# Hybrid decoder step: the decode state of the SSD branch, from the scan into the projection

## The chip, the cores and the metric

The program runs on one core of a Trainium2 chip. The metric is the device time of one execution in microseconds (us). The engines are PE (TensorE matmuls; PEld are its weight loads), DVE (VectorE), ACT (ScalarE), POOL (GpSimd) and SP, which issues most DMAs. L264 is line 264 of the kernel before.

## The reference, cut to what matters

One layer is run for a prompt (512 positions) and for 8 single decode tokens ("samples"); all 520 columns share the projection. The branch in question is a Mamba-2 SSD branch:

```
z, xBC, dt = split(rmsnorm(x) @ w_in)                 # z: 2048, xBC: 2048 + 4*128 + 4*128
x, B, C    = silu(causal_dwconv(xBC))                 # width 4; B, C: 4 groups of 128
dt         = softplus(dt + bias);  a = -exp(a_log)    # 32 heads of 64 channels, 8 heads to a group
h_t        = exp(dt_t * a) * h_(t-1) + dt_t * x_t * B_t^T      # h: heads x 64 x 128
y_t        = h_t @ C_t + d * x_t
out        = rmsnorm(y * silu(z)) @ w_ssd_o
```

For the prompt the recurrence is evaluated in 4 chunks of 128 positions for each of 4 groups. For each of the 8 samples it is one step: the old state (32 heads x 64 x 128, 1 MB) is read, decayed, gets an outer product added, is multiplied with C, and is written out.

## The kernel before, in words

Values are laid out with channels on the 128 partitions and the 520 columns along the free axis. A weight tile (1024 x 128 values, 512 KB) is loaded by SP, ACT makes its rounded high part (L231, into `ring`), POOL the low part (L254), and PE takes 48 matmuls of 260 columns for it (L264): high times high, high times low, low times high. Weight and result buffers are double, so ACT and POOL prepare the tile after next as soon as PE has left its slot.

`project_ssd` runs 42 weight tiles: two with dt and the gates, then 16 z tiles, then 24 tiles of x, B, C. A z tile costs ACT one SiLU from PSUM into `zt`. An x tile costs ACT a copy into `pad` and a SiLU behind the convolution, which DVE computes tile by tile (L584 to L596, chiefly the three passes of L589). `StepSizes` makes the step sizes of all heads. Its DVE part `dve_all` is one dependent chain of small operations that starts as soon as dt is out of PSUM (L648), and so runs beside the z tiles. It meets PE in `pe_rows` (behind z tile 4) and `pe_sums` (behind z tile 6), which wait for `ready`, and ACT in `act_b`, `act_c`, `act_d`, each with a table load. All engines meet at the end of the block.

`scan` has 16 turns (4 groups x 4 chunks). In a turn PE waits for the weighted mask product `m` of this turn (`ready`, L974), makes the fronts of the next turn (`pcb`, `pbc`, `px`), turns y of the last turn (L886), makes the new state part (L899) and the part from the old state (L902), waits for `gained` and makes the diagonal part (L908). ACT makes the decays (L931), POOL the copies for the turn after next, the scaling of the state (L837) and the gating (L855). DVE runs in the order `step`, `add_dx` (L1007), `read_state`, `weigh` (L971 to L974), `take_in` (L1019 to L1026). `step` and `read_state` are the sample state: each turn handles half of one sample's state (512 KB) as [channels, state] through DVE (L983, L994, L998), ACT (L940), PE (`rows_of_sample`, L880) and POOL (diagonals, L820), loaded and stored by SP. The block behind the scan is `merge_ssd`.

## Time and profile before

| what | us |
|---|---|
| median of 3 runs (1986.03 to 1988.69) | 1987.25 |
| profiled execution, its own time | 1988.79 |
| its span, first to last instruction | 1986.8 |
| PE busy (89% of the span) | 1775.4 |
| DVE busy (48%) | 947.3 |
| ACT busy (34%) | 673.7 |
| POOL busy (33%) | 650.1 |

The mean granted PE clock is 0.931 of full speed. "Busy" is the union of an engine's instructions; PE's includes overlapped instructions once. In the timeline a row starts with its start and its length in us; several like instructions are merged into one row ("x48" counts them), and a bracket tells how long the engine was idle before and what released it.

### The profile page before, as it was taken

The numbers are of one execution on the slowest core, as the hardware profiler recorded it, in microseconds if no ns is written. First come the engines' busy times: TensorE is split into PE (matmuls) and PEld (weight loads), VectorE is DVE, ScalarE is ACT, GpSimd is POOL, SyncE is SP. The second block draws the span as 40 slices with busy tenths as digits, with TensorE's granted clock in tenths as the row PEclk, the third lists the DMA queues.
The fourth block names the chain that finished last, engine by engine and source line by source line (L and its number), as shares of the span: only waits on it lengthen the run. The fifth ranks groups of instructions, "written<-read, shape, count | busy, mean of one in ns | idle before, by whom it ended". The sixth has DMA issues, their size and how long they took to land. (4 is left out here: it accounts for less than half of the span.)

```text
span 1986.8 us, 35065 instructions
## 1 busy us (share of the span) xinstructions
PE 1775.4 (89%) x13286; PEld 1600.0 (81%) x13286; DVE 947.3 (48%) x1598; ACT 673.7 (34%) x1336; POOL 650.1 (33%) x382
## 2 busy tenths in 40 slices
PE   6999977888799799879997795997998899999999
PEld 6999975565799799646665695996888799999999
DVE  5308886878631254237773212433223068788400
ACT  4443323433431232135551223315332233333221
POOL 2334332433334233114441242001233224444343
PEclk9999996867899899879998898999998999999999
DMA  4232212221322333212003221552533222222233
GB/s 134 74 95 85 84 42 104 96 84 54 117 85 84 124 101 123 88 39 90 1 0 112 80 87 61 159 180 106 213 109 115 76 73 86 94 94 86 80 90 118
DMA packets 58067, 185.03 MB, mean 93 GB/s; under 512 B 6694, under 2 KB 19366, under 8 KB 54566
## 3 DMA queue, kind: packets, MB, share of 16 engines
q1 hardware_dynamic: 56822, 181.91, 27.8%
q10 hardware_dynamic: 1168, 2.08, 0.3%
q8 instruction: 50, 0.82, 0.2%
q14 instruction: 27, 0.22, 0.0%
HBM read 166.08 MB, written 22.07 MB: 95 GB/s over the span
## 5 line engine op out<-in xcount | busy, mean ns | idle before, releaser
L254 POOL TENSOR_TENSOR mm_ring<-mm_raw,mm_ring 128x1024 fp32r<-128x1024 f32 x94 | 228.9, 2438 | 538.7 <-ACT mm_ring L231 367.3
L264 PE MATMUL up_pp<-h,mm_ring 128*128 128x260 f32 x2016 | 244.0, 284 | 3.0 <-POOL mm_ring L254 3.0
L264 PEld LDWEIGHTS up_pp<-h,mm_ring 128*128 128x128 f32 x2016 | 243.8, 189 | 3.2 <-ACT up_conv_s L2787 3.2
L264 PE MATMUL ssd_pp<-h,ssd_ring 128*128 128x260 f32 x1920 | 236.8, 285 | 9.2 <-POOL ssd_ring L254 9.2
L264 PEld LDWEIGHTS ssd_pp<-h,ssd_ring 128*128 128x128 f32 x1920 | 233.5, 190 | 12.2 <-issue 8.9
L231 ACT CAST mm_ring<-mm_raw 128x1024 fp32r<-128x1024 f32 x106 | 111.0, 1049 | 350.9 <-PE up_pp L264 239.0
L264 PE MATMUL up_pp<-act_t,mm_ring 128*128 128x260 f32 x1344 | 166.8, 286 | 7.1 <-POOL mm_ring L254 7.1
L264 PEld LDWEIGHTS up_pp<-act_t,mm_ring 128*128 128x128 f32 x1344 | 165.3, 192 | 7.8 <-issue 7.5
L254 POOL TENSOR_TENSOR ssd_ring<-mixed,ssd_ring 128x1024 fp32r<-128x1024 f32 x42 | 104.6, 2492 | 178.6 <-ACT ssd_ring L231 162.5
L264 PE MATMUL nq_pp<-h,nq_ring 128*128 128x260 f32 x960 | 122.2, 288 | 10.5 <-POOL nq_ring L254 10.5
L264 PEld LDWEIGHTS nq_pp<-h,nq_ring 128*128 128x128 f32 x960 | 119.2, 192 | 11.4 <-issue 10.6
L1732 POOL TENSOR_TENSOR ap_pr<-ap_pr,ap_den 128x1024 f32<-128x1024 f32 (+2 forms) x48 | 76.2, 1608 | 89.6 <-DVE ap_den L1886 89.6
L589 DVE SCALAR_TENSOR_TENSOR ssd_acc<-ssd_pad,c_rest,ssd_acc 128x512 f32<-128x512 f32 x72 | 92.0, 1277 | 12.1 <-DVE ssd_prod L585 3.4
L264 PE MATMUL ms_po<-ms_split,ms_ring 128*128 128x260 f32 x768 | 93.8, 285 | 2.9 <-DVE ms_split L1171 2.9
L264 PEld LDWEIGHTS ms_po<-ms_split,ms_ring 128*128 128x128 f32 x768 | 93.6, 191 | 3.3 <-POOL ms_ring L254 3.3
L254 POOL TENSOR_TENSOR ms_ring<-ms_raw,ms_ring 128x1024 fp32r<-128x1024 f32 x24 | 59.4, 2476 | 88.1 <-ACT ms_ring L231 82.2
L1982 ACT ACTIVATE ap_pr<-ap_pss,ap_nb 128x512 f32<-128x512 f32 (+3 forms) x128 | 66.2, 533 | 46.2 <-DVE ap_nb L1873 46.2
L254 POOL TENSOR_TENSOR nq_ring<-nq_raw,nq_ring 128x1024 fp32r<-128x1024 f32 x20 | 47.7, 2390 | 101.1 <-ACT nq_ring L231 85.4
L254 POOL TENSOR_TENSOR mn_ring<-mn_raw,mn_ring 128x1024 fp32r<-128x1024 f32 x16 | 38.7, 2420 | 109.6 <-ACT mn_ring L228 58.9
L2852 DVE SCALAR_TENSOR_TENSOR up_acc<-up_pad,c_rest,up_acc 128x512 f32<-128x512 f32 x88 | 66.1, 751 | 12.0 <-DVE up_prod L2848 3.0
L231 ACT CAST ssd_ring<-mixed 128x1024 fp32r<-128x1024 f32 x40 | 41.6, 1041 | 64.5 <-PE ssd_pp L264 59.6
L2846 DVE TENSOR_SCALAR up_acc<-up_pad,c_rest 128x512 f32<-128x512 f32 x44 | 59.2, 1347 | 6.7 <-ACT up_conv_s L2787 6.7
(431 smaller groups left out, 3108.1 us busy)
## 6 DMA issues: line engine op xcount, KB each, us to landing
mm_raw<-in_w_up SPq DMA_DIRECT2D x44, 512.0 KB, 3.6
mixed<-in_w_ssd SPq DMA_DIRECT2D x42, 512.0 KB, 3.6
mem_ring<-in_mem_kv SPq DMA_DIRECT2D x16, 1024.0 KB, 6.4
ms_raw<-in_w_ssd_merge SPq DMA_DIRECT2D x24, 512.0 KB, 3.6
mm_raw<-in_w_mkv_qm SPq DMA_DIRECT2D x24, 512.0 KB, 3.5
nq_raw<-in_w_qk SPq DMA_DIRECT2D x20, 512.0 KB, 3.6
mixed<-in_ssd_state SPq DMA_DIRECT2D x16, 512.0 KB, 3.6
out_s_ssd<-mixed SPq DMA_DIRECT2D x16, 512.0 KB, 2.6
```

Of the source, the lines that this page charges most:

```text
L231: act.copy(self.ring[:, b % 2, 0], self.raw[:, b % 2]).then_inc(self.high, 1)
L254: pool.tensor_tensor(self.ring[:, u, 1], self.raw[:, u], self.ring[:, u, 0].bitcast(F32), ALU.subtract).then_inc(self.low, 1)
L264: last = pe.matmul(out(n), self.ring[:, b % 2, wn, k], x[:, xn, chunk + k, part], start=start and k == 0 and wn + xn == 0, stop=stop and k ...
L589: o(dve.scalar_tensor_tensor(out=acc[:, u, PROMPT], in0=pad[:, u, k:k + SEQ], scalar=wt[:, k:k + 1], in1=acc[:, u, PROMPT], op0=ALU.mult, ...
L1732: pool.tensor_tensor(blk, blk, den[:, i, :, bs[0]:bs[-1] + 1].unsqueeze(3).broadcast_to([P, 2, len(bs), w]), ALU.mult).then_inc(scaled, 1)
L1982: ins = act.activation(pr[:, h, b, OFF[i]:OFF[i + 1]], of_scores(ch, j)[:, h, m, :], ACT.Exp, scale=-1.0, bias=nb[:, i, h, b:b + 1], accum ...
L2846: o(dve.tensor_scalar(acc[:, u, m, PROMPT], pad[:, u, m, 0:SEQ], tap(0), tap(FCONV), ALU.mult, ALU.add))
L2852: o(dve.scalar_tensor_tensor(out=acc[:, u, m, PROMPT], in0=pad[:, u, m, k:k + SEQ], scalar=tap(k), in1=acc[:, u, m, PROMPT], op0=ALU.mult, ...
```

## The change

The tiles of x, B, C now come right behind the first two tiles, and the 16 z tiles last. `dve_all` stands behind the last convolution on DVE; `pe_rows` stands behind z tile 4 (t == 3) on PE, `pe_sums` behind t == 4, and `act_b`, `act_c`, `act_d` on ACT behind the SiLU of t == 1, 3, 5. The sample state leaves the scan altogether. Its layout in memory is now [state row on 128 partitions, 2048 channels]. After t == 5 PE turns the samples' x, B and the decays (`set_up`). Then 16 pieces (half a sample each, [128, 1024], 512 KB) are worked between half z tiles: DVE multiplies a piece by its decay, PE makes the outer products of 8 rows by 512 columns into `total` (`outer`), DVE adds them, and after each second piece PE multiplies C by the whole sample's state into `yb` (`read_state`). Behind the last z tile y is copied out, turned by 16 small matmuls and merged into `zt`. The state goes through 4 slots; loads and stores stand on SP between the weight loads.

The diff, cut to its core:

```diff
...
-    nz, nx = DI // 2, XBC // 2
-    first_x = 1 + nz
-    turns = first_x + nx
+def project_ssd(nc, d, c, tiles_of_c, h, zt, xbct, dt_raw, gates_raw, w, results, scratch, spare):
+    nx = XBC // 2
+    first_x = 1
+    first_z = first_x + nx
+    PIECES_S = 2 * DEC
+    HALF_S = D_INNER // 2
+    START = 6
+    POINTS = 2 * (DI - START) - 1
...
+        own = s.sb("ss_state", [P, 2, HALF_S])
+        x4, y4 = steps.zone[:, 0, 0:512], steps.zone[:, 1, 0:512]
...
+            v = -(-p * PIECES_S // POINTS)
+            return v if v < PIECES_S and v * POINTS // PIECES_S == p else None
...
+            def store_state(v):
+                sp.wait_ge(s_added, v + 1)
+                sp.dma_start(of_state("out_s_ssd", v), slot(v)).then_inc(s_stored[v % 4], 16)
+                if 1 <= v and v + 3 < PIECES_S:
+                    sp.wait_ge(s_stored[(v - 1) % 4], 16 * ((v - 1) // 4 + 1))
+                    sp.wait_ge(s_read, (v - 1) // 2 + 1)
+                    load_state(v + 3)
+            load_state(0)
+            load_state(1)
+            stored_now = 0
+            for t in range(DI):
+                q = 2 * first_z + t
+                sp.wait_ge(w.low, q - 1)
+                w.load_piece(sp, first_z + t // 2, t % 2)
+                if t == START + 1:
+                    sp.wait_ge(steps.pe_order, 3)
+                    load_state(2)
+                    load_state(3)
+                while t > START + 1 and stored_now * POINTS // PIECES_S // 2 + START + 3 <= t:
+                    store_state(stored_now)
+                    stored_now += 1
...
-            some(1, 3)
-            steps.pe_rows(pe)
-            some(3, 4)
-            steps.pe_sums(pe)
-            some(4, turns)
...
+            def half_tile(t, second):
+                u, q = t % 2, 2 * first_z + t
+                if not second:
+                    pe.wait_ge(evacuated, q + 1)
+                    pe.wait_ge(w.low, q + 1)
...
+            def set_up():
+                pe.wait_ge(s_ready, 2)
+                for k in range(DI):
+                    g, rows = k // (DI // GROUPS), slice(32 * (k // (DI // GROUPS)), 32 * (k // (DI // GROUPS)) + DEC)
+                    pe.matmul(tr[rows, (k % (DI // GROUPS)) * P:(k % (DI // GROUPS) + 1) * P], xdt_s[:, k, :], ident[:],
+                              start=True, stop=True)
+                for g in range(GROUPS):
+                    pe.matmul(total[32 * g:32 * g + DEC, 0, 0:P], xbct[:, DI + g, SAMPLE], ident[:], start=True, stop=True)
+                pe.matmul(total[:, 1, 0:SSD_HEADS * DEC], c["ones"][0:SSD_HEADS, :],
+                          dsel.rearrange("p a b -> p (a b)"), start=True, stop=True).then_inc(s_turned, 1)
...
+                for m in range(2):
+                    rows = slice(32 * (2 * half + m), 32 * (2 * half + m) + DEC)
+                    mm = pe.matmul(total[:, m, :], btm[rows, q % 2, :], x4[rows, :], start=True, stop=True)
+                mm.then_inc(s_outer, 1)
...
+                pe.wait_ge(s_added, 2 * q + 2)
+                for g in range(GROUPS):
+                    mm = pe.matmul(yb[32 * g:32 * g + DEC, :], cd[:, g, q * DEC:(q + 1) * DEC],
+                                   slot(2 * q + g // 2)[:, (g % 2) * 512:(g % 2 + 1) * 512], start=False,
+                                   stop=q == DEC - 1, skip_group_check=True)
+                mm.then_inc(s_read, 1)
...
+            for t in range(DI):
+                for second in range(2):
+                    half_tile(t, second)
+                    if second and t == 3:
+                        steps.pe_rows(pe)
+                    if second and t == 4:
+                        steps.pe_sums(pe)
+                    if second and t == 5:
+                        set_up()
+                    p = 2 * (t - START) + second - 1
+                    v = piece_at(p) if p >= 0 else None
+                    if v is not None:
+                        if v and v % 2 == 0:
+                            read_state(v // 2 - 1)
+                        outer(v)
+            read_state(DEC - 1)
+            pe.wait_ge(s_rows, 1)
+            for k in range(DI):
+                g = k // (DI // GROUPS)
+                rows = slice(32 * g, 32 * g + DEC)
+                mm = pe.matmul(back[g][:, (k % (DI // GROUPS)) * DEC:(k % (DI // GROUPS) + 1) * DEC], y4[rows, (k % (DI // GROUPS)) * P:(k % (DI // GROUPS) + 1) * P],
+                               ident[rows, rows], start=True, stop=True)
+            mm.then_inc(s_y, 1)
...
+            for t in range(DI):
+                w.write_ahead(act, first_z + t // 2, t % 2, t // 2 == DI // 2 - 1)
+                w.finished(act, first_z + t // 2, t % 2)
+                act.activation(halves(zt[:, t, :]), pp[:, t % 2, :, 0:HALF], ACT.Silu).then_inc(evacuated, 1)
+                if t == 0:
+                    silu(XBC - 1, 1)
+                    act.wait_ge(cd_zeroed, 1)
+                    act.wait_ge(silu_done, XBC)
+                    act.copy(cd[:].rearrange("p g (s x) -> p g s x", s=DEC)[:, :, :, 0],
+                             xbct[:, DI + GROUPS:XBC, SAMPLE]).then_inc(cd_ready, 1)
+                if t == 1:
+                    steps.act_b(act)
+                if t == 3:
+                    steps.act_c(act)
+                if t == 5:
+                    steps.act_d(act)
...
-            dve.wait_ge(evacuated, 3)
-            steps.dve_all(dve)
...
+            steps.dve_all(dve)
+            dve.wait_ge(silu_done, XBC)
+            dve.memset(tr[:], 0.0)
+            dve.memset(total[:, 0, 0:P], 0.0)
+            dve.memset(yb[:], 0.0).then_inc(s_ready, 1)
...
+            dve.tensor_tensor(xdt_s[:], xbct[:, 0:DI, SAMPLE], dxs[:, :, 0, :], ALU.mult).then_inc(s_ready, 1)
...
+            dve.tensor_copy(x4, tr[:]).then_inc(s_taken, 1)
...
+            def decay(v):
+                heads = slice((v % 2) * SSD_HEADS // 2, (v % 2 + 1) * SSD_HEADS // 2)
+                st = slot(v).rearrange("p (a b) -> p a b", b=HEAD_P)
+                dve.wait_ge(s_landed[v % 4], 16 * (v // 4 + 1))
+                dve.tensor_tensor(st, st, dab[:, heads, v // 2].unsqueeze(2).broadcast_to([P, SSD_HEADS // 2, HEAD_P]),
+                                  ALU.mult).then_inc(s_decayed, 1)
+            def add(v):
+                st = slot(v).rearrange("p (a b) -> p a b", a=2)
+                dve.wait_ge(s_decayed, v + 1)
+                dve.wait_ge(s_outer, v + 1)
+                dve.tensor_tensor(st, st, total[:], ALU.add).then_inc(s_added, 1)
...
+            for v in range(PIECES_S):
+                if v + 1 < PIECES_S:
+                    decay(v + 1)
+                add(v)
+                if v % 2 and v // 2 + 2 < DEC:
+                    mask(v // 2 + 2)
+            dve.wait_ge(s_read, DEC)
+            dve.tensor_copy(y4, yb[:]).then_inc(s_rows, 1)
+            dve.wait_ge(s_y, 1)
+            o.settle()
+            for g in range(GROUPS):
+                part = xd[:, g * (DI // GROUPS):(g + 1) * (DI // GROUPS), :].rearrange("p a b -> p (a b)")
+                o(dve.tensor_tensor(part, part, back[g][:, 0:DI // GROUPS * DEC], ALU.add))
+            o.settle()
+            dve.wait_ge(evacuated, 2 + 2 * first_z + DI)
+            dve.tensor_tensor(zt[:, :, SAMPLE], zt[:, :, SAMPLE], xd[:], ALU.mult)
...
-                    if not (last and k == TT - 1):
-                        pe.wait_ge(read_out, v + 1)
-                        rows_of_sample(*on(g, k, 1))
...
-            def outers(g, k, first=False):
-                v = g * TT + k
-                act.wait_ge(on_rows, v + 1)
-                if not first:
-                    act.wait_ge(stepped, v)
-                for n in range(HC):
-                    ins = act.activation(xb[:, n, :], pbs[:, 0, n // (HC // G2)], ACT.Copy,
-                                         scale=xdt_s[:, (k % 2) * HC + n, bass.ds(g * 2 + k // 2, 1)])
-                ins.then_inc(outer, 1)
...
-            def step(g, k):
-                v = g * TT + k
-                dve.wait_ge(outer, v + 1)
-                dve.wait_ge(landed[k], 16 * (g + 1))
-                for n in range(HC):
-                    ins = dve.scalar_tensor_tensor(out=ring[:, k, n, :], in0=ring[:, k, n, :],
-                                                   scalar=dxs[:, (k % 2) * HC + n, 1, bass.ds(g * 2 + k // 2, 1)],
-                                                   in1=xb[:, n, :], op0=ALU.mult, op1=ALU.add)
-                ins.then_inc(stepped, 1)
...
-                for n in range(G2):
-                    ins = dve.tensor_tensor(hc[:, n * per:(n + 1) * per], ring[:, k, n * per:(n + 1) * per],
-                                            pbs[:, 1, n].unsqueeze(1).broadcast_to([P, per, STATE]), ALU.mult)
-                ins.then_inc(read_out, 1)
-                dve.wait_ge(read_out, v + 1)
-                o(dve.tensor_reduce(at(y_s, g * 2 + k // 2)[:, (k % 2) * HC:(k % 2 + 1) * HC], hc[:], AX_X, ALU.add))
...
-                    step(g, k)
...
-                    read_state(g, k)
...
-        "w_ssd": tiles(np.concatenate([first, wz, wxbc], axis=1)),
+        "w_ssd": tiles(np.concatenate([first, wxbc, wz], axis=1)),
```

## Rows read from the trace of the kernel before

**Rows 1.** Windows: length, busy PE, PEld, DVE, ACT, POOL, clock, DMA share, GB/s.

```profile
39.85:141.40 101.55, 101.55 (x820) 101.04 (x821) 26.87 (x30) 48.70 (x53) 38.67 (x16) 0.97 0.29 84
141.40:289.80 148.40, 142.16 (x1154) 139.22 (x1152) 117.64 (x176) 48.96 (x91) 58.29 (x23) 1.00 0.26 77
289.80:302.70 12.90, 0.00 (x0) 0.00 (x0) 6.94 (x17) 2.46 (x5) 0.00 (x0) 0.67 0.09 33
302.70:504.10 201.40, 167.15 (x680) 115.57 (x680) 162.52 (x336) 74.12 (x275) 74.79 (x112) 0.74 0.24 89
```

**Rows 2.** Timeline of PE in the projection (start us, us, instructions).

```profile
39.85 23.32 PE L264 MATMUL ssd_pp<-h,ssd_ring 128*128 128x260 f32 x192 [2.98 <-POOL ssd_ring L254]
...
76.91 5.05 PE L728 MATMUL nx_total<-dt_both,mixed 32*128 32x16 f32 x32
...
81.89 111.61 PE L264 MATMUL ssd_pp<-h,ssd_ring 128*128 128x260 f32 x912
```

**Rows 3.** Timeline of DVE and ACT at the step sizes.

```profile
37.91 2.08 DVE L648 TENSOR_SCALAR dt_t<-dt_raw,c_rest 32x520 f32<-32x520 f32 x1 [4.76 <-ACT dt_raw L512]
...
62.10 0.16 DVE L666 COPY dt_both<-dt_dts 32x8 f32<-32x8 f32 x1
...
95.50 1.05 ACT L231 CAST ssd_ring<-mixed 128x1024 fp32r<-128x1024 f32 x1 [2.80 <-PE ssd_pp L264]
...
99.07 0.29 DVE L680 TENSOR_TENSOR t_wend<-dt_dend,t_dtr 128x128 f32<-128x128 f32 x1 [17.85 <-ACT dt_dend L703]
```

**Rows 4.** Timeline of x tiles: POOL and DVE together, then the last convolution alone.

```profile
254.90 4.44 DVE L589 SCALAR_TENSOR_TENSOR ssd_acc<-ssd_pad,c_rest,ssd_acc 128x512 f32<-128x512 f32 x3 [0.26 <-DVE ssd_prod L585]
...
255.23 2.65 POOL L254 TENSOR_TENSOR ssd_ring<-mixed,ssd_ring 128x1024 fp32r<-128x1024 f32 x1 [3.91 <-ACT ssd_ring L231]
...
295.60 2.54 DVE L589 SCALAR_TENSOR_TENSOR ssd_acc<-ssd_pad,c_rest,ssd_acc 128x512 f32<-128x512 f32 x3
```

**Rows 5.** Timeline of PE: products in scan, attention and memory branch.

```profile
330.60 1.02 PE L899 MATMUL sc_pst<-sc_xend,sc_br 128*128 128x512 f32 x2
...
875.31 2.06 PE L1772 MATMUL ap_pss<-qk,ap_qs 64*128 64x512 f32 x4
...
1381.40 1.91 PE L2459 MATMUL mb_banks<-mem_ring,mb_qd 128*8 128x256 f32 x32
...
1383.25 5.99 PE L264 MATMUL mb_banks<-h,mm_ring 128*128 128x260 f32 x48
```

**Rows 6.** Costliest groups, 300 to 503 us: three DVE groups of the sample state.

```profile
L983 DVE SCALAR_TENSOR_TENSOR mixed<-mixed,dxs,sc_xb 128x128 f32<-128x128 f32 x128 | 36.7, 357 | 5.3 <-ACT sc_xb L940 5.2
...
L994 DVE TENSOR_TENSOR sc_hc<-mixed,sc_pbs 128x512 f32<-128x512 f32 x32 | 20.4, 679 | 0.0
...
L998 DVE TENSOR_REDUCE sc_y_s<-sc_hc 128x8 f32<-128x1024 f32 (+1 forms) x16 | 19.5, 1220 | 1.5 <-DVE sc_hc L994 0.3
```

**Rows 7.** Timeline of one turn of the scan with PE at full clock.

```profile
468.63 0.49 PE L865 MATMUL sc_pcb<-sc_bc 128*128 128x128 f32 x2 [1.43 <-DVE sc_m L974]
...
472.13 1.12 DVE L1007 SCALAR_TENSOR_TENSOR sc_yx<-xbct,c_rest,sc_pyd 128x128 f32<-128x128 f32 x4 [0.26 <-PE sc_pyd L886]
...
473.89 1.04 POOL L837 TENSOR_TENSOR sc_state<-sc_state,t_cdec 128x512 f32<-128x512 f32 x1 [6.15 <-PE sc_pyo L902]
...
476.94 1.21 DVE L974 TENSOR_TENSOR sc_m<-sc_seg,sc_pcb 128x1024 f32<-128x1024 f32 x1
```

**Rows 8.** The source line that makes m (min/median/max ns, first and last start).

```profile
L974 DVE TENSOR_TENSOR sc_m<-sc_seg,sc_pcb x16: 1208/1209/1222, 313.5 to 489.0; 128x1024 f32<-128x1024 f32 x16
```

**Rows 9.** Windows of 4 us in the scan (columns as in rows 1).

```profile
422.00:426.00 4.00, 4.00 (x16) 3.33 (x16) 2.19 (x8) 1.11 (x5) 0.00 (x0) 0.50 0.01 3
...
430.00:434.00 4.00, 2.05 (x11) 1.01 (x9) 3.81 (x6) 2.17 (x8) 3.37 (x6) 1.00 0.55 201
...
434.00:438.00 4.00, 4.00 (x17) 3.33 (x16) 2.99 (x10) 0.18 (x2) 0.00 (x0) 0.51 0.16 61
```

**Rows 10.** Timeline of DVE at the start of the block behind the scan.

```profile
504.17 0.06 DVE L1166 MEMSET zr<- 1x1 f32 x1 [0.79 <-PEq L748]
```

More of the change, by code:

```diff
@@ L440, in project_ssd, with piece_at @@
         dve_order, stored, silu_done = s.sem("ssd_dve"), s.sem("ssd_stored"), s.sem("ssd_silu_done")
+        s_landed, s_stored = [s.sem(f"ss_landed{u}") for u in range(4)], [s.sem(f"ss_stored{u}") for u in range(4)]
+        cd_zeroed, cd_ready, s_ready, s_turned, s_taken, s_masked, s_decayed, s_outer, s_added, s_read, s_rows, s_y = (
+            s.sem("ss_" + v) for v in ("cd_zeroed", "cd_ready", "ready", "turned", "taken", "masked", "decayed", "outer",
+                                       "added", "read", "rows", "y"))
         block = ctx.enter_context(nc.Block())
+        def piece_at(p):
+            v = -(-p * PIECES_S // POINTS)
+            return v if v < PIECES_S and v * POINTS // PIECES_S == p else None
         @block.sync
@@ L466, in _ @@
         def _(pe):
-            def some(first, stop):
-                with pe.Fori(first, stop) as i:
-                    for u in range(2):
-                        pe.wait_ge(evacuated, i * 2 + (u + 1))
-                        w.multiply(pe, i, u, lambda n: pp[:, u, n, 0:HALF], h, 0, HALF_PARTS)
+            ident = c["ident"]
             pe.wait_ge(first_landed, 16)
@@ L480, in _ @@
             pe.wait_ge(rest_landed, 16)
-            some(1, 3)
-            steps.pe_rows(pe)
-            some(3, 4)
-            steps.pe_sums(pe)
-            some(4, turns)
+            with pe.Fori(first_x, first_z) as i:
+                for u in range(2):
+                    pe.wait_ge(evacuated, i * 2 + (u + 1))
+                    w.multiply(pe, i, u, lambda n: pp[:, u, n, 0:HALF], h, 0, HALF_PARTS)
+            def half_tile(t, second):
[3 more added lines that the diff above has]
+                    pe.wait_ge(w.low, q + 1)
+                for k in range(KC // 2 * second, KC // 2 * (second + 1)):
+                    for wn, xn in ((0, 0), (0, 1), (1, 0)):
+                        for n, part in enumerate(HALF_PARTS):
+                            mm = pe.matmul(pp[:, u, n, 0:HALF], w.ring[:, u, wn, k], h[:, xn, k, part],
+                                           start=k == 0 and wn + xn == 0, stop=k == KC - 1 and wn == 1)
+                if second:
+                    mm.then_inc(w.used, 1)
@@ L512, in _ @@
                 act.copy(halves(dst[:]), pp[0:rows, u, :, 0:HALF]).then_inc(evacuated, 1)
-            def some_z(first, stop):
-                with act.Fori(first, stop) as i:
-                    for u in range(2):
-                        w.write_ahead(act, i, u, False)
-                        w.finished(act, i, u)
-                        act.activation(halves(at(zt, (i - 1) * 2 + u)), pp[:, u, :, 0:HALF], ACT.Silu).then_inc(
-                            evacuated, 1)
-            steps.act_b(act)
-            some_z(1, 3)
-            steps.act_c(act)
-            some_z(3, 5)
-            steps.act_d(act)
-            some_z(5, first_x)
             act.wait_ge(state_landed, 16)
@@ L532, in silu, with turn @@
                 act.activation(at(xbct, t), acc[:, u, :], ACT.Silu).then_inc(silu_done, 1)
[L534 removed]
+            def turn(i, first=False):
                 for u in range(2):
                     t = (i - first_x) * 2 + u
[L537 removed]
+                    w.write_ahead(act, i, u, False)
                     w.finished(act, i, u)
@@ L544, in turn @@
                         silu(t - 1, 1 - u)
-            turn(first_x, False, first=True)
-            tile_loop(act, first_x + 1, turns, turn)
-            silu(XBC - 1, 1)
+            turn(first_x, first=True)
+            with act.Fori(first_x + 1, first_z) as i:
+                turn(i)
+            for t in range(DI):
[14 more added lines that the diff above has]
+                    steps.act_d(act)
         @block.vector
```

154 lines of the change are left out of this document (69 added, 85 removed).

## The prediction

> **What bounds the kernel now.** I read the page first (PE is busy 89% of the span), then windows cut at the borders of the two stages that the change touches. In the projection's z tiles PE has no idle time: 101.55 of 101.55 us, 16 tiles and the two interludes. Its x tiles take 148.4 us for 24, 6.18 each against 23.32/4 = 5.83 for a z tile, and then comes a gap of 12.9 us without a matmul, in which the last convolutions and the end of the block run [rows 1, 2]. The scan takes 201.4 us at a mean clock of 0.74; there DVE (162.5 us) and PE (167.2 us) are both below the span, so a chain through both sets the pace, not one engine [rows 1]. One turn shows it [rows 7]: a front starts at 468.63, the next waits for the m that ends at 478.15, so a turn at full clock takes some 9.6 us. Within it, fronts and turning of y end at 472.1, then DVE does add_dx, both products and the sum of read_state, the weighing, m. The mean turn is longer, 175.5/15 = 11.7 us from m to m [rows 8], because PE's clock falls to half in most turns: from 430 to 434 us PE is busy only 2.05 us of 4, and in the next 4 us the clock is 0.51 [rows 9].
>
> **The projection.** I count S, from the end of the last x tile to the start of the scan. Before, 12.9 us of gap stand there, and the z part with its 101.55 us stands ahead of the x tiles, 114.5 in all. The x tiles themselves keep their 148.4 us. S is made of:
>
> *z tiles 1 to 4, 26 us.* The convolution lags PE, and before it had POOL for itself at the end: three passes took 2.54 us. With POOL writing the next tile's low part they take 4.44 [rows 4]. Now z tiles follow, POOL works on, and the last two convolutions stay at the x pace of some 6.4 us, so ACT's SiLUs and casts hold the first z tiles: the last convolution ends 15 us after the last x tile instead of 9, and z tile 4 ends at 26, not at 4 x 5.83 = 23.3. (The Trainium skill, SBUF — State Buffer, "SBUF: two separate sides", says that a GpSimd instruction holds the port pair that it shares with VectorE to its end, an exclusive lock. By that rule the delay is there as I count it; without it the last convolution would end 6 us sooner and S would be some 5 us less. The trace agrees, with 4.44 against 2.54 us.)
>
> *First stall, 11 us.* `dve_all` now starts behind the last convolution, at 15.4. From its first instruction to `ready` it took 37.91 to 62.26 = 24.4 us [rows 3]; two of POOL's spells, which lengthen a row of DVE by 2 us each [rows 4], fall away, and ACT's part comes a little later: 21.5. So `ready` comes at 37, and PE stands in `pe_rows` from 26 to 37. ACT stands in `act_c` behind it, hence no further casts, hence POOL too; they have two tiles ready, which covers what follows. Before, the same wait was nothing, since the chain ran under four z tiles. This is the step on which most depends: cover gone, 11 us; between 8 (no POOL spell in the chain) and 14 (the chain at 24.4).
>
> *z tiles 5 and 6 with the interludes, 22.6.* `pe_rows` 0.8. After the stall the clock is low; a tile behind an interlude took some 7.6 us (the stretch from 81.89 has 19 tiles in 111.61 us, 5.87 each where 5.77 is the usual pitch: 1.9 us too many, and its first tile has them). Twice 7.6, and `pe_sums` 6.6 (5.05 of it in one row [rows 2]). S is 59.6 here.
>
> *Second stall, 6.7 us.* `act_d` needs z tile 6 finished. Before, from ACT's cast at such a tile end (95.50) to DVE's next step of the chain (99.07) were 3.6 us [rows 3]. Then DVE copies dxs, clears three PSUM areas and makes two small products, 3.1 us by 0.68 us for 512 columns. PE waits for all of it in `set_up`. Between 5 and 9. S = 66.3.
>
> *set_up, 8.5 us.* 21 products, 20 with 128 columns. The nearest row is two records, one product of 128 columns, 0.49 us with its tail at full clock [rows 7]; behind one another some 0.24 a product, twice that at half clock, where PE will be after the stall. 20 x 0.24 = 4.8 is the lower bound, 9.6 the upper. I take 8.5. S = 74.8.
>
> *z tiles 7 to 16, 58.3.* Nothing new beside the pieces: 10 x 5.83. S = 133.1.
>
> *The pieces, 27.* An outer pair has two products of 512 columns in different row strips; attention's two products of 64 rows and 512 columns in two strips took 2.06 us at half clock, so 1.05 at full: 16 x 1.05 = 16.8. A read has four products in four column strips; the memory branch's 16 such products of 256 columns took 1381.40 to 1383.25, 1.85 us, so four of 512 columns 0.93; I take 1.0: 8.0. One product of 512 columns alone lasts 1.02 us [rows 5], so without overlap the two would be 2.04 and 4.08: upper bounds. 0.1 us for each of 24 changes: 2.4. (The Trainium skill, TensorEngine Tiling (Array Packing), "Key Properties", says that changing the tiling mode drains TensorE. That speaks against products scattered between half tiles, and gives no figure. The trace shows the next weight tile's first matmul right behind the memory branch's 16 products, so the 2.4 us may well be too much; by the rule alone they would be too little.) DVE has 1.25 us for each decay and each add (m, 1024 columns: 1.21 [rows 7]), 5.3 us a tile with the masks and at most 2.1 of POOL's lock, against PE's 8 to 9 us: hidden. The loads: 32 transfers of 512 KB leave the scan (where they were hidden: DMA share 0.24) and stand on SP between the weight loads. Behind each odd store SP waits for a read of PE, with the next weight load queued behind it; that load then comes in the tile before the one before it is cast, some 4 us after it could, with 8 to 9 us a tile to land in: hidden, and ACT, POOL and PE wait for it only if a tile is under 6 us. S = 160.1.
>
> *The tail, 8.6.* y copied out 0.7, 16 products like the 5.05 us row, four small adds 0.8, the last product 0.3, 0.8 for the engines' steps, 0.8 at the border of blocks, for which DVE was idle 0.79 [rows 10]. S = 168.7. ACT's last SiLU and SP's last stores end under it.
>
> So the scan starts 168.7 - 114.5 = 54.2 us later.
>
> **The scan.** Taken off DVE per turn: (36.7 + 20.4 + 19.5)/16 = 4.8 us [rows 6]; off ACT 2.2, off PE a product of 1 to 2 us, off POOL two diagonals of 0.6. What counts is the chain: front and y turned 3.5 us after m, add_dx 1.12, two weighings 1.3, m 1.21: 7.2 with steps. read_state's 2.5 (and its wait of 0.3) leave it; step never was on it at full clock. Next is POOL: its scaling starts 5.3 us after the front (473.89 - 468.63), takes 1.04, and its copies 1.1 before the front after next may start: 7.4 [rows 7]. In each third turn of the first three groups POOL also makes the selector (1.9 us): 9.4. PE itself needs 6.8 at full clock, but 12.8 at half.
>
> The clock decides. Before, a stretch with PE busy some 2 us in 4 is followed by half clock (1.2 of 2.4 GHz), though PE is then busy throughout [rows 9]; it comes back mostly within the turn, near the state products. Now the holes are 0.6 us in an ordinary turn and 2.4 in the three with the selector. I count 10 turns of 7.5, 3 of 9.4 with 3.5 us of low clock behind each, and the first two at half clock as they were before (9 and 11): 133.7, against 175.5 from the first m (started at 313.5) to the last (at 489.0) [rows 8]. That is -41.8. The end of the last turn loses one step and the samples' merge: -1.7. Bounds: all turns but three at 7.5 with no low clock, 118 (-57); all PE-bound at half clock, 15 x 12.8 = 192 (+17).
>
> **Sum.** +54.2 - 43.5 = +10.7 us on the profiled execution, 1988.8 to 1999.5. That execution lies 1.5 us above the median of the three runs, so on the median: 1987.25 + 10.7 = 1998.
>
> **The rivals.**
> 1. *Faster (ends on the other side): the scan's clock never falls.* One mechanism: with holes of 0.6 us PE stays at full clock, even over the selector's 2.4 us. For it: a whole turn runs at full clock behind a hole of 1.4 us [rows 7]. Against: 2.4 us is more than that. Turns 118, so -59.2 for the scan and -5.0 in all, 1982; with set_up at its lower bound (-3.7) 1979. The old time is reached at a mean turn of 8.2 us, 4 us less at 7.9.
> 2. *No difference within 4 us:* stalls at their lower bounds (-5) and a mean turn of 8.6: 1988.
> 3. *Products in strips do not overlap*: 16 x 1.0 + 8 x 3.1 = +40, 2038; only the outer pairs fail to: +16, 2014. Against: both rows above.
> 4. *The scan is bound by PE at half clock*: 192 instead of 133.7, 2056. For it: from 422 to 426 us PE is busy throughout and the clock stays 0.50 [rows 9]. Against: it is back at full by the end of such turns. The Trainium skill (TensorE: Matmul & The Clock Gate, "Part 4: PE-mode transpose") says that transposes do not count as activity for the clock; a turn keeps its eight and loses a dense product, and by that rule it goes this way.
> 5. *The sample state is hidden wholly, as said of it*: no stalls, as if dve_all kept its cover: -18, 1980. The order of the program speaks against it.
>
> **Chances.** The forecast (+4 to +22) 0.55; rival 1 with 5: 0.2; rival 2: 0.13; rival 3: 0.08; rival 4: 0.04. The measurement can tell some 0.2%, 4 us. Faster 0.2, same 0.15, slower 0.65. Leaving rival 4, the no-overlap end of 3, and the far end of 1 out: 1978 to 2020; the forecast's own range is 1991 to 2009.
>
> **What would show it.** Right: PE idle about 11 us behind the fourth z tile, released by DVE's copy of dts, and 7 behind the sixth; outer and read rows of about 1 us; PE's tiles 7 to 16 without idle before them; a scan of about 158 us at a clock over 0.8, fronts released by POOL's copies as often as by m. Wrong: an outer pair of 2 us; DVE's decay waiting for a DMA; z tiles waiting for POOL or for a weight load late on SP; a scan with the clock as before.

## The result, and the profile after

The kernel after takes 1991.43 us (median of 20 runs, 1985.34 to 1998.26) against 1986.64 us before (20 runs, 1983.28 to 1992.95): ratio 1.0024, 95% interval 1.0014 to 1.0034, so +4.8 us. The forecast was +10.7: the sign came out and the path is the one foretold, but the way to the start of the scan was priced too dear. The profiled execution doesn't show the loss: its span is 1986.4 us against 1986.8. Its own time, 1988.17, is 3.3 below the median, that of the profile of before 2.2 above. All ratios below are to the kernel before. Now and then an execution runs some per cent longer at a lower clock; the one of these among the experiments' own runs (2088.16 us, in e3_cover) is left out of its median.

Windows of the kernel after, cut at the first z tile, the start of the scan, the two stages inside, and the end of the scan (columns as in [rows 1]):

```profile
39.04:186.10 147.06, 141.76 (x1152) 139.16 (x1153) 118.30 (x172) 49.75 (x91) 58.95 (x24) 1.00 0.29 93
186.10:344.07 157.97, 138.95 (x1022) 114.14 (x1022) 83.93 (x106) 35.74 (x48) 37.26 (x15) 0.94 0.45 150
...
253.00:339.60 86.60, 85.74 (x609) 64.32 (x608) 47.09 (x43) 14.99 (x19) 20.10 (x8) 1.00 0.63 212
339.60:344.10 4.50, 2.54 (x36) 2.38 (x32) 1.46 (x6) 0.03 (x1) 0.01 (x1) 1.00 0.01 4
344.10:503.50 159.40, 130.88 (x648) 96.92 (x648) 84.17 (x158) 39.84 (x148) 56.30 (x80) 0.81 0.02 7
```

The scan took 201.4 us at clock 0.74 [rows 1] and takes 159.1 at 0.81 (the window runs 0.3 us past its end at 503.2). It starts at 344.07 where it started at 302.70, 41.4 us later. What leaves the scan comes back as 43.5 us between the last x tile and the scan (157.97 against 101.55 + 12.90).

PE's timeline in that stretch, with the waits that end its idle time:

```profile
205.38 5.99 PE L551 MATMUL ssd_pp<-h,ssd_ring 128*128 128x260 f32 x48 [0.53 <-POOL ssd_ring L254]
220.01 1.06 PE L889 MATMUL ssd_tr<-c_rest,dt_zone 32*128 32x32 f32 x8 [8.64 <-DVE dt_both L844]
221.00 7.82 PE L551 MATMUL ssd_pp<-h,ssd_ring 128*128 128x260 f32 x48
...
230.21 3.74 PE L906 MATMUL nx_total<-dt_both,mixed 32*128 32x16 f32 x32
233.88 7.57 PE L551 MATMUL ssd_pp<-h,ssd_ring 128*128 128x260 f32 x48
247.75 3.69 PE L560 MATMUL ssd_tr<-c_rest,ss_xdt 128*8 128x128 f32 x29 [6.30 <-DVE ss_xdt L732]
...
253.01 6.03 PE L551 MATMUL ssd_pp<-h,ssd_ring 128*128 128x260 f32 x48
258.97 1.13 PE L576 MATMUL nx_total<-dt_zone,ss_btm 8*128 8x512 f32 x4
260.03 3.13 PE L551 MATMUL ssd_pp<-h,ssd_ring 128*128 128x260 f32 x24
263.08 1.13 PE L576 MATMUL nx_total<-dt_zone,ss_btm 8*128 8x512 f32 x4
264.14 3.17 PE L551 MATMUL ssd_pp<-h,ssd_ring 128*128 128x260 f32 x24
267.24 1.04 PE L584 MATMUL ssd_yb<-ss_state,ss_cd 128*8 128x512 f32 x8
268.22 1.13 PE L576 MATMUL nx_total<-dt_zone,ss_btm 8*128 8x512 f32 x4
...
282.51 0.70 PE L576 MATMUL nx_total<-dt_zone,ss_btm 8*128 8x512 f32 x2 [0.86 <-DVE ss_state L757]
...
340.48 0.72 PE L609 MATMUL ssd_tr<-c_rest,dt_zone 8*128 8x8 f32 x5 [0.81 <-DVE dt_zone L769]
```

Both forecast stalls are there, behind the fourth and behind the sixth z tile, each released by DVE as foretold. Read the pieces by their starts: an outer pair 258.97 to 260.03, 1.06 us; a half tile 260.03 to 263.08, 3.05; a read 267.24 to 268.22, 0.98. In all the pieces PE waits once, 0.86 us, for DVE's add.

DVE's chain under the first stall (first and last row and two between), the passes of the x tiles' last convolution ahead of it, and the start of the block behind the scan:

```profile
195.52 4.64 DVE L714 SCALAR_TENSOR_TENSOR ssd_acc<-ssd_pad,c_rest,ssd_acc 128x512 f32<-128x512 f32 x3
...
200.88 0.48 DVE L826 TENSOR_SCALAR dt_zone<-dt_raw,c_rest 32x520 f32<-32x520 f32 x1
...
205.25 0.42 DVE L832 TENSOR_SCALAR dt_zone<-dt_zone 32x520 f32<-32x520 f32 x1 [3.11 <-ACT dt_zone L869]
...
218.56 0.69 DVE L842 SCALAR_TENSOR_TENSOR dt_zone<-dt_zone 32x520 f32<-32x520 f32 x1
...
219.80 0.16 DVE L844 COPY dt_both<-dt_zone 32x8 f32<-32x8 f32 x1
...
503.21 0.06 DVE L1244 MEMSET zr<- 1x1 f32 x1 [2.55 <-PEq L924]
```

The last convolution's three passes take 4.64 us where the last one of before took 2.54 [rows 4]: z tiles now follow, and POOL goes on. `dve_all` runs 200.88 to 219.96, 19.1 us; before it took 24.4 [rows 3]. The two rows of before that answer to L832 and L842:

```profile
43.51 0.42 DVE L654 TENSOR_SCALAR dt_p<-dt_e 32x520 f32<-32x520 f32 x1 [0.64 <-ACT dt_e L691]
...
58.78 2.78 DVE L664 SCALAR_TENSOR_TENSOR dt_dts<-dt_p,dt_t 32x520 f32<-32x520 f32 x1
```

Four rows of the chain were so lengthened before, beside POOL's low part (L648 2.08 us, L649 2.78, L656 2.59, L664 2.78), and none is now (0.48, 0.69, 0.69, 0.69): 7.7 us less. DVE's wait for ACT's exponential is 2.5 us longer, 3.11 against 0.64, since ACT first has a SiLU of the last x tile, a cast, a SiLU of a z tile and a table load to do.

The source line that makes m, and PE's waits in the scan (us in total, times, longest):

```profile
L1105 DVE TENSOR_TENSOR sc_m<-sc_seg,sc_pcb x16: 1207/1209/1222, 354.8 to 489.9; 128x1024 f32<-128x1024 f32 x16
```

```profile
PE sc_pcb L1018 <- POOL sc_xs L974: 14.1, 8, 4.1
PE sc_pcb L1018 <- DVE sc_m L1105: 5.6, 5, 3.7
```

From the first m to the last 135.1 us, 9.0 a turn, where it was 175.5 and 11.7 [rows 8]. Behind the first front, fronts waited mostly for m before (19.9 us in 11 waits, POOL 3.0 in 2). Now, without the 4.15 us of the first front, they wait 9.9 us in 7 waits for POOL's copies and 5.6 in 5 for m. The dearest turns have the selector in POOL's queue. One of them, POOL and PE together:

```profile
454.98 1.04 POOL L992 TENSOR_TENSOR sc_state<-sc_state,t_cdec  x1 [5.80 <-PE sc_pyo L1050]
455.98 1.89 POOL L977 TENSOR_TENSOR sc_sel<-c_first,c_rest 64x1024 fp32r<-64x1024 f32 x1
457.82 0.28 POOL L972 COPY sc_bc<-xbct 128x128 f32 x1
...
459.02 0.48 PE L1018 MATMUL sc_pcb<-sc_bc 128*128 128x128 f32 x2 [2.50 <-POOL sc_xs L974]
```

### The profile page after: what moved, and what is told of

The parts are those of the page before. It is cut to its first block and busy times, and to the rows that moved or that the text cites. A ratio compares the mean times of both kernels' runs of the same rounds, so it can differ in the third digit from the quotient of the medians.

```text
span 1986.4 us, 34750 instructions
## 1 busy us (share of the span) xinstructions
PE 1776.1 (89%) x13456; PEld 1593.9 (80%) x13456; DVE 917.9 (46%) x1473; ACT 624.4 (31%) x1198; POOL 630.1 (32%) x351
## 3 DMA queue, kind: packets, MB, share of 16 engines
q10 hardware_dynamic: 1168, 2.08, 0.3%
## 5 line engine op out<-in xcount | busy, mean ns | idle before, releaser
L264 PE MATMUL ssd_pp<-h,ssd_ring 128*128 128x260 f32 x1152 | 141.8, 284 | 8.0 <-POOL ssd_ring L254 8.0
L264 PE MATMUL nq_pp<-h,nq_ring 128*128 128x260 f32 x960 | 122.1, 288 | 10.5 <-POOL nq_ring L254 10.5
L264 PEld LDWEIGHTS nq_pp<-h,nq_ring 128*128 128x128 f32 x960 | 119.1, 192 | 11.4 <-issue 10.7
L551 PE MATMUL ssd_pp<-h,ssd_ring 128*128 128x260 f32 x768 | 101.5, 292 | 1.6 <-POOL ssd_ring L254 1.6
L714 DVE SCALAR_TENSOR_TENSOR ssd_acc<-ssd_pad,c_rest,ssd_acc 128x512 f32<-128x512 f32 x72 | 97.9, 1360 | 10.5 <-DVE ssd_prod L710 0.3
L254 POOL TENSOR_TENSOR nq_ring<-nq_raw,nq_ring 128x1024 fp32r<-128x1024 f32 x20 | 47.8, 2391 | 101.0 <-ACT nq_ring L231 85.3
```

Of the source, the lines that this page charges most:

```text
L254: pool.tensor_tensor(self.ring[:, u, 1], self.raw[:, u], self.ring[:, u, 0].bitcast(F32), ALU.subtract).then_inc(self.low, 1)
L264: last = pe.matmul(out(n), self.ring[:, b % 2, wn, k], x[:, xn, chunk + k, part], start=start and k == 0 and wn + xn == 0, stop=stop and k ...
L551: mm = pe.matmul(pp[:, u, n, 0:HALF], w.ring[:, u, wn, k], h[:, xn, k, part], start=k == 0 and wn + xn == 0, stop=k == KC - 1 and wn == 1)
L714: o(dve.scalar_tensor_tensor(out=acc[:, u, PROMPT], in0=pad[:, u, k:k + SEQ], scalar=wt[:, k:k + 1], in1=acc[:, u, PROMPT], op0=ALU.mult, ...
```

## The experiments

**What the state costs in either place** (e1_before_no_state, e2_after_no_state). First the kernel before without its sample state: the passes over it leave the scan's turns, on every engine.

```diff
 # turn k of the scan, DVE, PE, ACT, POOL
-                    step(g, k)
-                    read_state(g, k)
-                        rows_of_sample(*on(g, k, 1))
-                        outers(*on(g, k, 1))
-                        diagonals(*on(g, k, 2))
```

> The kernel before with the whole sample state left out of the scan (its loads, stores, diagonals, broadcast products, outer products, step and read of DVE; the samples' y keeps only the d*x part, the state output is not written). Theory (the chain front, turning of y, add_dx, weighing, m sets the turn; POOL's selector adds 2 us in three turns): the scan becomes as long as the scan after the change, 159 us instead of 201, so about 1944 us, 42 under before. Rival (PE at half clock bounds the turns): at most 15 us under before. Rival (part of the scan's gain came from the DMAs or from the other order of tiles): clearly less than 42.

Measured: 1947.57 us, ratio 0.9808 (0.9793 to 0.9822), 39 under before. Its scan takes 158.2 us (303.87 to 462.03) at clock 0.82, that of the kernel after 159.1 at 0.81: what the change gains in the scan is, as far as single profiles can tell, the state's leaving it and nothing of the other order of tiles. Then the kernel after without its `set_up`, pieces and tail, and without the state's transfers:

```diff
-                    if second and t == 5:
-                        set_up()
...
-                        outer(v)
-            read_state(DEC - 1)
```

> The changed kernel with the sample state left out of the projection (set_up, outer, read_state, the products that turn y back, DVE's decays, adds and masks, loads and stores of the state; the samples' y keeps only d*x, the state output is not written). The order of tiles and interludes stays. Theory by the terms of the trace after: second stall 6.3, set_up 5.3, 24 product groups 26.5, tail 3.6, and 1 to 2 us of low clock go: 42 us under the changed kernel, about 1949. Against the kernel before without the state it keeps what the order alone costs: first stall 8.6 + slower z tiles 2.3 + clock 2 - part of the gap: +5. Rival (the pieces slow the z tiles by more than their own time, through DMA or the port shared by DVE and POOL): more than 50 under the changed kernel.

Measured: 1948.48 us, ratio 0.9823 (0.9809 to 0.9837), 43 under after. So the two orders of the tiles, without the state, are 0.9 us apart, which their intervals don't part; the +5 expected for the order is not there. The state costs 39 us in the scan and 43 between the z tiles. Moving it to TensorE did not make it cheaper: PE has no slack there, so nearly every microsecond of its pieces (28.7 us) and of the second stall, `set_up` and the tail (16.1) is one of the span, while in the scan much of the state's DVE work (76.6 us in three groups [rows 6]) lay beside PE's.

**More cover for the first stall** (e3_cover). The two interludes one z tile later, the pieces from the eighth tile on.

```diff
-    START = 6
+    START = 7
...
-                    if second and t == 3:
+                    if second and t == 4:
                         steps.pe_rows(pe)
```

> The changed kernel with both interludes, set_up and the start of the pieces one z tile later (START 7, 16 pieces in 17 points). Theory: the first stall (8.6 us) shrinks by a z tile to about 3 and the clock stays up more; nothing else changes: 5 to 6 us under the changed kernel, about 1986, equal to before. Rival (the state's loads are on the edge: DVE already waits 23 us for them, in one place into PE): with denser pieces PE waits for DVE at outer, and half or more of the 5.8 comes back; the time stays within 2 us of the changed kernel.

Measured: 1993.6 us (six executions, 1989.01 to 1997.11), ratio 1.0031 (1.0019 to 1.0043). The kernel after has 1.0024 (1.0014 to 1.0034): no difference can be told. PE's waits between the first z tile and the scan in this run:

```profile
PE ssd_tr L560 <- DVE ss_xdt L732: 6.3, 1, 6.3
PE ssd_tr L889 <- DVE dt_both L844: 5.0, 1, 5.0
...
PE nx_total L576 <- DVE ss_state L757: 0.9, 1, 0.9
...
PE nx_total L576 <- DVE mixed L757: 0.8, 1, 0.8
```

The stall fell from 8.64 to 5.0 us, not to 3: POOL's low part of one more tile now falls on DVE's chain, and one row of it takes 2.72 us again instead of 0.69:

```profile
220.21 2.72 DVE L842 SCALAR_TENSOR_TENSOR dt_zone<-dt_zone 32x520 f32<-32x520 f32 x1
```

The stretch from the first z tile to the scan is 157.9 us, as in the kernel after. The pieces, packed closer, added a wait of 0.8, less than the half of the gain that the rival needs. The two tiles behind the stall took 8.66 and 8.23 us (starts 224.67 and 239.26) instead of 7.82 and 7.57, and `pe_sums`' products 4.61 instead of 3.74, with PE longer at half clock. That is not shown to come from the edit: the same three rows take 8.51, 8.11 and 4.76 us in the profile with the selectors up front and 8.01, 6.04 and 3.74 in the second one of the kernel after, whose z part is not edited, and their stretches are 160.0 and 155.8 us. So the theory of 5 to 6 us fell, the time stayed where the rival had it (2.2 us over after), and what took the 3.6 us of stall back stays open. The scan, which this edit doesn't touch, was 139.4 us from m to m in this profile against 135.1.

**The state's operands first** (e4_early). `wend` and the clearing of `yb` go behind what PE waits for in `set_up`.

```diff
-        dve.wait_ge(exped, 1)
-        do(dve.tensor_tensor(wend[:], dend[:], dtr[:], ALU.mult))
         dve.wait_ge(pe_order, 3)
         do(dve.tensor_copy(dxs...
-            dve.memset(yb[:], 0.0).then_inc(s_ready, 1)
...
+            dve.wait_ge(steps.exped, 1)
+            dve.tensor_tensor(steps.wend[:], steps.dend[:], steps.dtr[:], ALU.mult)
+            dve.memset(yb[:], 0.0)
             dve.wait_ge(s_turned, 1)
```

> The changed kernel with DVE's end of the step sizes turned round: dxs and set_up's operands first, the operation that waits for ACT's act_d (wend) and the clearing of yb behind them. Theory: the second stall (6.3 us) goes to nothing, and set_up runs at full clock (5.3 to about 4.9): 7 us under the changed kernel, about 1984.5. Rival (DVE's wait was not the last one; pex or a DMA is late next): 0 to 3 us.

Measured: 1984.58 us, ratio 0.9994 (0.9982 to 1.0007), 6.9 under the kernel after. PE's timeline at `set_up`:

```profile
237.80 7.76 PE L551 MATMUL ssd_pp<-h,ssd_ring 128*128 128x260 f32 x48
245.49 2.05 PE L560 MATMUL ssd_tr<-c_rest,ss_xdt 128*8 128x128 f32 x29
...
248.64 6.03 PE L551 MATMUL ssd_pp<-h,ssd_ring 128*128 128x260 f32 x48
```

`set_up` follows the tile without idle time and takes 3.15 us instead of 5.26: the clock is full where no stall comes before it. In the kernel after, DVE's `wend` waited in its queue for ACT's exponential (10.5 us of idle in front of it), and the operands stood behind it. PE then waited once less, 6.3 us, and its products were 2.1 us shorter.

**Do products in strips overlap?** (e5_strips_shared) Both outer products in one row strip, all four reads in one column strip.

```diff
-rows = slice(32 * (2 * half + m), 32 * (2 * half + m) + DEC)
+rows = slice(0, DEC)
...
-mm = pe.matmul(yb[32 * g:32 * g + DEC, :], cd
+mm = pe.matmul(yb[0:DEC, :], cd
```

> The kernel after, but both outer products of a piece use the first row strip (rows 0 to 7) and all four C products of a read the first column strip, so that nothing of TensorE can overlap between strips; counts, sizes and order are the same, but the values of the sample state's outer products and y are other ones. My theory (the strips' products run side by side, hence 1.06 us for an outer pair of 512 columns and 1.0 us for a read of four times two): an outer pair takes 1.7 to 2.1 us and a read 3.3 to 4.1 us, in all 16 x 0.8 + 8 x 2.7 = +34 us less a few us of waits that PE had anyway, so about 2024 us. Rival: 1.0 us is what such products cost one behind the other, since few rows or few output rows go faster: then both rows stay as they are and the time is that of the kernel after, 1991.

Measured: 2028.6 us, ratio 1.0215 (1.0197 to 1.0232), 37 over after. PE's timeline:

```profile
259.34 1.98 PE L576 MATMUL nx_total<-dt_zone,ss_btm 8*128 8x512 f32 x4
261.25 3.13 PE L551 MATMUL ssd_pp<-h,ssd_ring 128*128 128x260 f32 x24
...
269.29 3.60 PE L584 MATMUL ssd_yb<-ss_state,ss_cd 128*8 128x512 f32 x8
272.82 1.98 PE L576 MATMUL nx_total<-dt_zone,ss_btm 8*128 8x512 f32 x4
```

From start to start a pair takes 1.91 us and a read 3.53: 16 x 0.85 + 8 x 2.55 = 34 us. So two products in two row strips go 1.8 times as fast as in one, and four in four column strips 3.6 times. The prediction's 1.05 and 1.0 came from rows of other stages and held.

**The selectors up front** (e6_selectors_early). POOL makes all four where it waits for the first front. The edit also writes PE's loop over the groups out, which no run tried by itself.

```diff
-        sel = s.sb("sc_sel", [R, HPG, P], F32R)
+        sel = s.sb("sc_sel", [R, GROUPS, HPG, P], F32R)
...
             copy(0, 1)
+            for n in range(1, GROUPS):
+                select(n)
...
-                    if k == 2 and not last:
-                        pool.wait_ge(fronted, v + 2)
-                        select(g + 1)
```

> The kernel after, but POOL makes all four selectors of the scan up front, into four buffers, instead of one in the third turn of each group. My theory: the three holes of 2.4 us in front of the fronts shrink to the ordinary 0.6 us (-5.5 us in all), and with them the stretches of half clock behind them, so that the scan takes 10 to 14 us less and the mean clock in it rises from 0.81 to 0.88 or more: 1979 us (1977 to 1985), and the spread between executions becomes smaller, since it lies in how long the clock stays at half behind a hole. Against that: POOL is at the beginning of the scan ahead of the first front for 3 x 1.9 us more if the copies of the first turn do not come first. Rival (the low clock has nothing to do with the selector): -2 us at most for three holes that other waits fill, mean clock as before.

Measured: 1977.54 us, ratio 0.9951 (0.9934 to 0.9968), 13.9 under after. Behind the first front, none waits for POOL any more. The clock of its scan is 0.85, not 0.88, and that the spread would shrink is not shown (six executions, 1972.88 to 1984.35). Together with the operands first (e7_early_and_selectors):

> The sample state's operands first (the run e4_early, 7 us under the kernel after) together with the selectors up front. They touch different blocks, so both theories add them: 1984.6 + (e6 - 1991.4). By my theory of the clock in the scan 1972 us (1969 to 1978), which would be under the kernel before by more than 0.5%. Rival (selectors do nothing): 1984.

Measured: 1969.25 us (1965.09 to 1972.81), ratio 0.9917 (0.9901 to 0.9932): under both kernels. The source line of m in this run, and windows of its first 32 us of the scan and the rest; the same windows of the kernel after follow:

```profile
L1110 DVE TENSOR_TENSOR sc_m<-sc_seg,sc_pcb x16: 1207/1209/1221, 346.1 to 465.9; 128x1024 f32<-128x1024 f32 x16
```

```profile
335.35:367.35 32.00, 24.75 (x115) 18.79 (x116) 11.73 (x18) 9.52 (x32) 13.90 (x18) 0.68 0.00 1
367.35:479.20 111.85, 97.00 (x535) 72.36 (x533) 72.39 (x138) 30.10 (x117) 42.53 (x62) 0.91 0.03 10
```

```profile
344.07:376.07 32.00, 25.28 (x85) 18.60 (x85) 9.75 (x15) 9.12 (x30) 5.55 (x11) 0.52 0.00 0
376.07:503.15 127.08, 105.60 (x566) 78.32 (x564) 74.33 (x141) 30.41 (x117) 50.76 (x70) 0.89 0.02 9
```

From m to m 119.8 us, 8.0 a turn, in both runs with this edit so far. The holes alone explain 3 x 1.9 = 5.7 us; the rest is clock. But the 15.3 us between these two profiles mix two things: the first 32 us, where this run got 0.68 and the kernel after 0.52, and the rest.

**The kernel after once more** (e8_after_again), for a second profile.

> The kernel after once more, for a second profile. If the spread between its executions (1985 to 1998) lies in the scan's clock, the stretch from the last x tile to the scan is 158 us again within 1 us, the memory branch and the rest likewise within 2 us, and the scan's length differs by what the whole span differs (129 to 141 us from its first to its last m). If it lies in the projection, the scan is 135 us from m to m again.

Measured: 1992.86 us in one execution, span 1991.1. Its windows of the same kind:

```profile
343.09:375.09 32.00, 24.76 (x115) 18.80 (x116) 11.74 (x19) 9.57 (x33) 8.33 (x15) 0.69 0.00 1
375.09:505.02 129.93, 108.86 (x534) 79.55 (x532) 72.38 (x138) 29.95 (x116) 47.96 (x65) 0.82 0.02 9
```

The same program has its first 32 us at 0.52 once and at 0.69 once: 85 matmul records against 115. So that part is not the selectors' doing. For the rest I compare runs that begin it with the same work left (534 or 535 records): 129.9 us here and 121.7 in the run with the operands first, 113.3 and 111.9 with the selectors up front. With 565 or 566: 127.1 in the kernel after, 119.4 in the run below. By these profiles the selectors are worth some 8 us or more, by the medians 13.9 and 15.3 (1984.58 less 1969.25): more than their holes. The expectation that only the scan varies fell: the scan is 161.9 us here against 159.1, the stretch ahead of it 155.8 against 158.0 (the sixth z tile ran at full clock, 6.04 us), and the 1486 us behind the scan are 2.8 us longer (1991.1 - 505.1 against 1986.4 - 503.2), with no edit at all. Behind the scan the profile of before had 1482.6 us, that of after 1483.2, and those of the other runs 1482.9 to 1489.2.

**The selectors up front in the kernel before** were meant to tell whether this is worth as much without the change. I expected 0 to -4 us. There is no time for it: the three further buffers don't fit beside the ring of the state. Only the trace of before speaks, with PE's waits in its scan:

```profile
PE sc_pcb L865 <- DVE sc_m L974: 19.9, 11, 2.6
...
PE sc_pcb L865 <- POOL sc_xs L809: 3.0, 2, 1.6
```

A front waited for POOL 3.0 us in all, so some 3 us are to be had directly there; what the clock would add stays open. So it isn't known whether the 14 us belong to the change or could have been had without it.

**All three edits** (e10_all_three).

> Early operands and selectors up front (the run e7_early_and_selectors, 1969.3 us) with the cover of e3_cover as well: the two interludes one z tile later, the pieces spread from the eighth tile. In e3_cover the first stall fell from 8.7 to 5.0 us, yet the scan started as late as in the kernel after: the tiles behind the stall took 1.5 us longer and PE waited once more for DVE's add (0.8 us). My theory: the same gives back most of it here, -1 us (1966 to 1971). Rival: the cover failed only because the operands' stall followed it at low clock, and with that stall gone it pays its 3.7 us: 1965.5 or less.

Measured: 1966.9 us (1961.77 to 1975.7), ratio 0.9896 (0.9878 to 0.9915). PE's waits between the first z tile and the scan:

```profile
PE ssd_tr L894 <- DVE dt_both L851: 5.0, 1, 5.0
...
PE nx_total L581 <- DVE mixed L764: 1.7, 2, 0.9
PE nx_total L581 <- DVE ss_state L764: 1.7, 2, 0.9
```

The stall is 3.6 us shorter again, four waits for DVE's add take 3.4 back, as the rival of the first run with cover had it, and the stretch is 151.7 us (148.6 without the cover, 150.7 in the run with the operands alone). From m to m the scan takes 126.5 us here, not 119.8. The intervals of this run and the one without cover overlap: nothing gained that can be told.

## Why the prediction was right in its path and too dear in its price

The steps, in the prediction's terms, against the profile after (us):

| step | forecast | measured |
|---|---|---|
| z tiles 1 to 4 | 26 | 25.6 |
| first stall | 11 | 8.6 |
| z tiles 5, 6, interludes | 22.6 | 21.4 |
| second stall | 6.7 | 6.3 |
| `set_up` | 8.5 | 5.3 |
| z tiles 7 to 16 and pieces | 85.3 | 86.6 |
| tail | 8.6 | 4.5 |
| sum | 168.7 | 158.3 |
| last x tile's end to the scan, added | +54.2 | +43.8 |
| x tiles and what lies ahead | 0 | -2.4 |
| the scan | -43.5 | -42.3 |
| behind the scan | 0 | +0.5 |
| the span | +10.7 | -0.4 |

The added stretch is the sum less the 114.5 of before. The step that failed is this sum S, the way from the last x tile to the scan: 158.3 us where I had 168.7. Three of its terms were too dear, together by 9.7 us:

- *`set_up`, 8.5.* I took 0.24 us a product at full clock from a row of one product, 0.49 us, tail included [rows 7]. Behind one another the 20 products took 4.63 us at a clock of 0.51 (247.75 to 252.38) and 2.52 at full (the run with the operands first, 245.49 to 248.01): 0.23 and 0.13 each; the last product, of 256 columns, took 0.63. My lower bound of 4.8 was the price at half clock.
- *The tail, 8.6.* The 5.05 us row [rows 2] ran at a mean clock of 0.72; the same products take 3.74 us in the kernel after, at full clock. And they are larger, 32 rows and 16 columns in one row strip, where the tail's have 8 and 8 and lie in four: its 16 products took 2.5 us (340.48 to 342.95). The border of the blocks took 0.3 (DVE's last product ends at 343.80, the scan starts at 344.07), not 0.8, and the engines' steps, another 0.8 of the sum, some 0.2.
- *The first stall, 11.* The chain took 19.1 us, not 21.5: I took off two of POOL's spells, 4 us, where four fell away, 7.7 us. ACT's part came later by 2.5 us, where I had added about 1. The two errors partly offset each other. 8 to 14 was the range, 8.6 is inside.

The x tiles, put at no change, ended 2.4 us earlier in this profile; that is not shown to be the change's doing, for in the eight other profiles with x tiles first the first z tile starts at 186.4 to 190.6 us, in this one at 186.1.

The right steps: the convolution held back by POOL (three passes 4.64 us, `dve_all` starts 15.1 us behind the last x tile, 15.4 forecast; the Trainium skill, SBUF — State Buffer, "SBUF: two separate sides", says why, and the trace agrees: in DVE's rows a pass over the state takes 1.22 us alone and 2.38 or 3.40 beside POOL's low part, 2.38 us long). The second stall, 6.3 of 6.7, with its cause measured by e4_early. The pieces, 28.7 of 27: 86.6 less 10 tiles of 5.79 (528 matmuls in 63.70 us in the run without state). Of them 16 x 1.06 + 8 x 0.98 = 24.8, one wait of 0.9, and 3.0 for the going back and forth, 0.12 for each of the 24 groups of products, where I had 0.1: a half tile between pieces takes 3.05 to 3.10 us, half of 5.79 is 2.90. (The Trainium skill, TensorEngine Tiling (Array Packing), "Key Properties", says that changing the tiling mode drains TensorE; the trace agrees in that the next half tile takes 0.15 to 0.2 us longer, and cannot tell a drain from another cause.) DVE and the transfers stayed hidden but for 0.86 us, though DVE's decay waited for a DMA 11 times, 22.8 us in all, which I had named as a sign of being wrong.

The scan, -42.3 of -43.5, is right in sum and in its turn: 135.1 us from m to m where I had 133.7. That it is so close is partly luck: the five profiles with this scan and the state between the z tiles have 129.6 to 139.4. Its reasons hold too: turns with the selector have holes of 2.36 to 2.50 us with half clock behind, though half clock also comes behind holes of 0.7 (at 405.9 us), and taking the selector away gave in two runs of three what rival 1 promised for a scan without low clock, 119.8 us (118). But the low clock did not vanish with it (0.91 behind the first 32 us), so rival 1's mechanism is only partly this one. Rival 2, no difference within 4 us, came nearest in size, at +4.8; rival 3 is excluded by e5_strips_shared; rival 4 by the scan's 159.1 us, at a clock of 0.89 behind its first 32 us. (By the Trainium skill, TensorE: Matmul & The Clock Gate, "Part 4: PE-mode transpose", it would have gone rival 4's way; here the trace does not bear that out, with 0.89 in turns of nine transposes, not eight as I counted, beside 21 other products.) Rival 5 is excluded by the stalls.

On luck: the sum was made for the profile, and there the change is -0.4 us, 11 below the forecast: 10.4 of it from S, 2.4 from the x tiles, and 1.7 the other way from the scan and what lies behind it. The median's +4.8 lies nearer the forecast, and inside its own range of 1991 to 2009, only because the profile of after is 3.3 us below its median and that of before 2.2 above. Executions of one program differ by 3 us behind the scan, 2 us ahead of it and 3 us in it, so two profiles can't be subtracted to less than some 5 us.

What stays open is why the scan starts at clock 0.50 to 0.52 for 32 us in four profiles (after, e3_cover, e5_strips_shared, e10_all_three), at 0.57 in e2_after_no_state, and at 0.68 to 0.71 in the five others with the state out of it.

## What to carry to other kernels

Work moved from a stage with slack on an engine to a stage that this engine fills costs its whole time there: here 39 us became 43. Before moving it, look at what a moved chain's queue holds ahead of the operand that the busy engine waits for; two instructions moved behind it gave back 7 us, and one constant made early (with PE's loop written out) 14, more than the move lost. Price a run of small products by the pitch between starts, never by one record.

## What the runs showed of the hardware

- Small fp32 products in different strips overlap almost fully: two of 8 rows and 512 columns take 1.06 us against 1.91 in one strip, four of 8 output rows 0.98 against 3.53. A half weight tile behind such products takes 3.05 to 3.10 us, otherwise 2.90.
- 20 small products in a row, 8 output rows and 128 columns each: 4.63 us at granted clock 0.51, 2.52 at full. 16 with 8 rows and 8 columns in four row strips: 2.5 us.
- Many DVE operations that read SBUF alone are lengthened beside POOL's low part (2.4 us): 0.69 us becomes 2.72 or 2.78, 1.22 becomes 2.38 or 3.40. DVE's add of the outer products, which reads one input from PSUM, is not: 1.22 us at 269.46, while POOL runs from 268.53 to 270.91.
- How long PE stays at half clock behind the same stall differs between executions: the two tiles and the sums behind it take 17.8 to 21.4 us in profiles whose projection is the same, so a stall shortened by 3.6 us can't be found again in one profile's total.
- PE's mean clock in the same first 32 us of the scan is 0.52 or 0.69 in two executions of one program.
